# First key pair computed chunk by chunk from small pieces, two-unit boundaries, and new instruction lists, in an eight-core decoder layer

## The chip, the cores and the metric

The kernel runs as one program on the 8 cores of one Trainium2 chip. Each core has TensorE (PE in the profile), VectorE (DVE), ScalarE (ACT), GpSimd (POOL) and SyncE (SP, which here only issues DMAs). The metric is the device time of the slowest core in microseconds. The profile shows one execution, on the slowest core.

## The reference, cut to what matters

One layer of a decoder for a prompt of 1024 tokens and 8 sample tokens, D_MODEL 1024, 8 heads with two 64-wide maps each:

```python
h = _rms_norm(x, g_mix);  z = h @ w_in            # u 512 | q 1024 | k 1024 | v 1024 | gates 2048
q, k = _rope(...), _rope(...)
o = softmax(q1 k1) v - lam * softmax(q2 k2) v      # causal, per-head RMSNorm afterwards
merged = gate_pool * (pool_mixer(u) @ w_pool_proj) + gate_attn * (o @ w_attn_proj)
x = x + merged @ w_o
x = x + square(relu(_rms_norm(x, g_mlp) @ w_up)) @ w_down
y = _rms_norm(x, g_final)
```

Each core owns 128 prompt tokens and one sample token; it makes the keys of all 1024 tokens for itself.

## The kernel before

**Numbers in two parts.** Every fp32 operand is split into a high part (ScalarE: a copy to a rounded type) and a low part (VectorE: the original minus the high part). A product is three runs of matmuls: high by high, low by high, high by low. A weight unit is 128 x 1024 (512 KB). `load(j)` on SyncE brings unit j into its slot, ScalarE's `split(j)` writes `w_hi`, VectorE's `split(j)` writes `w_lo`, and TensorE then uses the unit. There are 129 units, and 20 slots that units share; a load waits until the slot's unit before has been used. `slots_of_units` chooses the slots from the order of the work.

**Stages.** `PHASE1`: K (keys of the first head pair, item `("K", 0)`, `first_keys`), Kc (keys of pairs 1 to 3 in three chunks of 342 tokens, `keys(p, c)`), sums and rb (row factors of the norm), u, q, two gates. `PHASE2`: for each head S (scores), T (transposes of the weight map), and for pairs AX (weighted x), V, O. `PHASE3`: rest of the gates, the sample's attention, `grp` and `pool` (pooling branch), `attn`, `wo`, `n2`, `up`, `down`, and `nf` (final norm).

**Order.** Five engines run five straight programs that meet at semaphores. TensorE follows `ITEMS` (the three PHASE lists). ScalarE and VectorE follow `ACT_ITEMS` and `DVE_ITEMS`, lists written out in full. SyncE's queue is the order of the loads, GpSimd's is in the code. An engine whose next instruction waits does nothing behind it. So the place of an item in a list decides what waits for it.

**First stage.** SyncE loads g_mix, the two units of pair 0, x in 8 tiles of 128 input channels (each x tile covers all three token chunks, 128 x 3 x 342, 513 KB), then `x_own` and units 2, 3. For each tile kt ScalarE writes `x_hi` and a square, VectorE `x_lo` and a running sum `x_sum`. `first_keys` runs 18 matmuls for each kt into six banks (two outputs by three chunks) and can finish none of the chunks before the last kt.

**Names used later.** S, T, AX: as above. `rotate(p, c)` (VectorE) applies the rotary tables to a key chunk; `shuffle_keys(p)` and `shuffle_queries` (GpSimd) reorder rows by 8 DMAs each into `k_raw` and `q_raw`; `ksplit` (both engines) makes `k_hi`, `k_lo`; `qsplit` makes `q_hi`, `q_lo`, which S of head 0 needs; `ropes` is the query rotation; `xn` makes `n_hi`, `n_lo` of the normed x, which AX needs and whose loads wait for the keys of pair 3; `sp` is the sample's key product on VectorE with the gathered `k_pages`. `BANKS12` are two PSUM banks that u, q and gate items use in turn.

`wo` and `up` units each need all eight tiles of `m_hl` or `x1_hl`. The unit of n = 0 waits tile by tile in its high by high run (`product(..., ready=...)`), the others follow.

## Time and profile before

| | |
|---|---|
| median of 3 runs | 460.48 us (456.88 to 475.17) |
| the profiled execution | 460.12 us |
| its span on the slowest core (core 2) | 458.3 us |
| spans of the 8 cores | 448.0 to 458.3 us |
| granted TensorE clock, mean by core | 0.958 to 0.982 |
| busy: PE, DVE, ACT, POOL | 410.6 (90%), 373.6 (82%), 274.9 (60%), 65.4 (14%) us |

The busy times overlap; none of the engines is busy throughout. The difference between 460.12 and 458.3 lies outside of the span of the instructions. Matmuls take twice as long while the clock is at the lower of its two levels (granted 0.5 instead of 1.00).

### The profile page before, as it was taken

How to read it: one execution, taken by the hardware profiler on the slowest of the kernel's cores; microseconds unless marked ns; L12 is line 12 of the kernel's file. 1: busy time of each engine (PE TensorE's matmuls, PEld its weight loads, DVE VectorE, ACT ScalarE, POOL GpSimd, SP SyncE). 2: the span in 40 equal slices, each digit the busy share in tenths (PEclk: the TensorE clock that was granted, in tenths of full speed). 3: DMA queues.
4: the chain of work that ended last, by engine and by line, in shares of the span. 5: the costliest groups of instructions: out<-in, count | busy, mean ns of one | idle time of the engine just before them, and what ended most of it. 6: DMA issues, size and time to landing. Idle time of an engine off the chain costs nothing.

```text
span 458.3 us, 8770 instructions; the slowest of 8 cores (448.0 to 458.3 us)
## 1 busy us (share of the span) xinstructions
PE 410.6 (90%) x3494; PEld 360.2 (79%) x3494; DVE 373.6 (82%) x601; ACT 274.9 (60%) x463; POOL 65.4 (14%) x95
## 2 busy tenths in 40 slices
PE   0999999997998579989999888779988999989994
PEld 0888688886876469989899778448987999989994
DVE  2694896677688999889687777968998989979994
ACT  4875341334344959576566333748577889998941
POOL 0001003301230300000000832952011000000000
PEclk9999999998999879999999997989988999999999
DMA  6687318568488902150410678918999999999901
GB/s 182 226 289 205 101 51 224 152 202 231 111 266 260 284 22 94 37 194 1 162 71 19 202 272 241 280 46 238 333 318 340 282 328 334 341 313 317 340 14 46
DMA packets 30760, 91.29 MB, mean 199 GB/s; under 512 B 5120, under 2 KB 9728, under 8 KB 30592
## 3 DMA queue, kind: packets, MB, share of 16 engines
q1 hardware_dynamic: 27296, 80.16, 55.2%
q0 software_dynamic: 3424, 10.59, 7.8%
q8 instruction: 27, 0.44, 0.4%
q14 instruction: 13, 0.11, 0.1%
HBM read 83.81 MB, written 2.19 MB: 188 GB/s over the span
## 4 chain that ended last, share of the span: by engine, by line
PE 27%; issue 24%; DVE 11%; ACT 3%; DMA 2%; POOL 2%; DVEq 0%; POOLq 0%; ACTq 0%
PE ps L742 16%; PE ps L752 8%; DVE w_lo L1325 3%; DMA k_pages<-in_cache_k,page_x 2%; PE ps L938 2%; POOL o_rstd L1837 1%; DVE k_pages L1573 1%; ACT n_hi L1127 1%; POOL k_pages L1889 1%; ACT w_hi L1070 1%; PE ps L1001 1%; DVE prob L1519 1%; DVE o_diag L1627 0%; DVE ax L1556 0%; DVE x_hl L1357 0%
## 5 line engine op out<-in xcount | busy, mean ns | idle before, releaser
L1325 DVE TENSOR_TENSOR w_lo<-w_raw,w_hi 128x1024 bf16<-128x1024 f32 x129 | 151.2, 1218 | 11.7 <-ACT w_hi L1070 11.2
L1070 ACT ACTIVATE w_hi<-w_raw 128x1024 fp32r<-128x1024 f32 x129 | 129.0, 1047 | 40.5 <-DMA w_raw<-in_w_units 40.5
L797 PE MATMUL ps<-x_hi,w_hi 128*128 128x342 f32 x144 | 64.5, 448 | 2.9 <-issue 2.9
L1078 ACT ACTIVATE low<-ps 128x130 f32<-128x130 f32 (+1 forms) x60 | 16.1, 276 | 58.6 <-PE ps L752 58.3
L742 PE MATMUL ps<-h_own,w_hi 128*128 128x260 f32 x288 | 47.1, 309 | 0.7 <-DVE gates L1333 0.7
L799 PE MATMUL ps<-x_hi,w_lo 128*128 128x342 bf16 x144 | 47.6, 331 | 0.0
L798 PE MATMUL ps<-x_lo,w_hi 128*128 128x342 f32 x144 | 46.4, 322 | 0.0
L887 PE MATMUL ps<-weightsT,n_hi 128*128 128x512 f32 (+7 forms) x256 | 44.5, 316 | 0.4 <-DVE ax L1556 0.2
L742 PEld LDWEIGHTS ps<-h_own,w_hi 128*128 128x128 f32 x288 | 39.9, 202 | 4.9 <-issue 4.1
L887 PEld LDWEIGHTS ps<-weightsT,n_hi 128*128 128x128 f32 x256 | 39.5, 189 | 3.8 <-issue 1.2
L742 PE MATMUL ps<-x_hl,w_hi 128*128 128x260 f32 x256 | 40.0, 297 | 1.6 <-DVE x_hl L1357 1.6
L742 PE MATMUL ps<-ff_hl,w_hi 128*128 128x260 f32 x256 | 38.4, 292 | 1.3 <-ACT w_hi L1070 1.3
L742 PEld LDWEIGHTS ps<-x_hl,w_hi 128*128 128x128 f32 x256 | 33.4, 191 | 2.2 <-DVE x_hl L1357 2.0
L742 PEld LDWEIGHTS ps<-ff_hl,w_hi 128*128 128x128 f32 x256 | 32.5, 189 | 1.5 <-issue 1.5
L797 PEld LDWEIGHTS ps<-x_hi,w_hi 128*128 128x128 f32 x144 | 29.4, 204 | 3.1 <-issue 3.0
L799 PEld LDWEIGHTS ps<-x_hi,w_lo 128*128 128x128 bf16 x144 | 14.1, 98 | 17.9 <-issue 1.0
L798 PEld LDWEIGHTS ps<-x_lo,w_hi 128*128 128x128 f32 x144 | 27.7, 193 | 0.0
L752 PE MATMUL ps<-h_own,w_lo 128*128 128x130 bf16 x288 | 23.7, 224 | 2.4 <-DVE w_lo L1325 2.4
L1817 POOL DMA_DIRECT2D k_raw<-k_rot x32 | 15.8, 503 | 61.4 <-DVE k_rot L1455 61.4
L1078 ACT ACTIVATE low<-ps,g_mix 128x256 f32<-128x256 f32 x32 | 14.6, 467 | 15.6 <-PE ps L892 15.5
L892 PE MATMUL ps<-weightsT,n_lo 128*128 128x256 bf16 (+7 forms) x256 | 22.4, 228 | 0.3 <-DVE n_lo L1503 0.3
L1519 DVE CUSTOM_DVE_ANT_0 prob<-ps,mask 128x1024 f32<-128x1024 f32 x16 | 18.9, 1221 | 3.7 <-PE ps L858 3.6
(249 smaller groups left out, 779.0 us busy)
## 6 DMA issues: line engine op xcount, KB each, us to landing
w_raw<-in_w_units SPq DMA_DIRECT2D x128, 512.0 KB, 8.5
x_raw<-in_x_keys_t SPq DMA_DIRECT2D x8, 513.0 KB, 13.8
k_raw<-k_rot POOLq DMA_DIRECT2D x32, 128.2 KB, 5.2
...
q_raw<-q_r POOLq DMA_DIRECT2D x8, 65.0 KB, 4.8
```

Of the source, the lines that this page charges most:

```text
L742: pe.matmul(out, w_hi[s_][:, w], moving(i), start=start and i == 0, stop=False)
L752: mm = pe.matmul(out[:, 0:n], w_lo[s_][:, w], top(moving(i)[:, 0:n]), start=False, stop=stop and i == kts - 1)
L797: pe.matmul(out, w_hi[s_][:, w], x_hi[:, c, kt], start=kt == 0, stop=False)
L798: pe.matmul(out, w_hi[s_][:, w], x_lo[:, c, kt], start=False, stop=False)
L799: mm = pe.matmul(out, w_lo[s_][:, w], top(x_hi[:, c, kt]), start=False, stop=kt == KT - 1)
L887: pe.matmul(out[:, :, RUN * kt:], n_hi[:, kt, d], at_hl[:, :, a0:a1], start=kt == 0, stop=False)
L892: mm = pe.matmul(out[:, 0:2, RUN * kt:], n_lo[:, kt, d], top(at_hl[:, 0:2, a0:a1]), start=False, stop=kt == KT - 1)
L1070: act.activation(w_hi[SLOT[j]][:, 0:n], w_raw[SLOT[j]][:, 0:n], ACT.Copy).then_inc(s_whi, 1)
L1078: act.activation(low_of(u, n), lo_part(u, n), ACT.Copy, scale=scale).then_inc(s_low, 1)
L1325: dve.tensor_tensor(w_lo[s_][:, 0:n], w_raw[s_][:, 0:n], w_hi[s_][:, 0:n].bitcast(F32), ALU.subtract).then_inc(s_wlo, 1)
L1519: dve.tensor_tensor_reduce(prob[:, i % 4], src, mask[:], -SCALE, 3.0e38, ALU.add, ALU.min, nbias[:, i % 4:i % 4 + 1]).then_inc(s_max, 1)
L1817: pool.dma_start(k_raw[dst, 2 * p + hh], k_rot[p][src, x]).then_inc(s_shuf[p], 16)
```

## The change

- **First key pair.** x is laid out by chunk. The two units' weights come in 4 pieces of 256 columns (each of both units), x's first chunk in 4 pieces beside them, the other two chunks in halves. `first_split` and `x` items now work on pieces and on (chunk, kt). `first_keys` finishes one chunk after the other, and its matmuls come 6 to a kt. Squares have buffers of their own for each (chunk, kt), which partly lie in slots 14 and 15, so the first loads of these slots wait for the sums.
- **Boundary pairs.** `boundary_pair` runs tiles 0 to 5 of units 0 and 1 of `wo` (and of `up`), high and low, and only then tiles 6 and 7 of both.
- **Outputs.** `outputs(h)` waits for `ax_hl` tile pair by tile pair for even h.
- **Lists.** `PHASE1`, `PHASE2`, `PHASE3`, `ACT_ITEMS` and `DVE_ITEMS` are new; with the first, the slots of many units change.

```diff
-PHASE1 = [("K", 0), ("sums",), ("Kc", 1, 0), ("rb",), ("Kc", 1, 1), ("Kc", 1, 2), ("u", 0), ("Kc", 2, 0), ("u", 1), ("u", 2),
-    ("Kc", 2, 1), ("u", 3), ("q", 0), ("q", 1), ("Kc", 2, 2), ("q", 2), ("q", 3), ("q", 4), ("Kc", 3, 0), ("q", 5), ("q", 6),
-    ("q", 7), ("Kc", 3, 1), ("gate", 1), ("Kc", 3, 2), ("gate", 2)]
+PHASE1 = [("K", 0), ("Kc", 1, 0), ("sums",), ("Kc", 1, 1), ("rb",), ("Kc", 1, 2), ("Kc", 2, 0), ("Kc", 2, 1), ("u", 0),
+    ("u", 1), ("q", 0), ("u", 2), ("u", 3), ("q", 1), ("q", 2), ("Kc", 2, 2), ("q", 3), ("Kc", 3, 0), ("q", 4), ("q", 5),
+    ("q", 6), ("q", 7), ("Kc", 3, 1), ("gate", 1), ("Kc", 3, 2), ("gate", 2)]
...
-            load(0)
-            load(1)
-            sp.dma_start(x_raw[:, :, 0], t_in["x_keys_t"][0]).then_inc(s_xin[0], 16)
+            for i in range(PIECES):
+                cols = slice(2 * i * P, 2 * i * P + 2 * P)
+                sp.dma_start(w01_raw[:, :, UNIT:][:, :, cols], t_in["w_units"][0:2, :, cols].rearrange("u p n -> p u n")).then_inc(
+                    s_first[i], 16)
+                sp.dma_start(x_raw[:, 0, 2 * i:2 * i + 2], t_in["x_keys_t"][0, i]).then_inc(s_xin[0][i], 16)
+            for c in range(1, NC):
+                for i in range(2):
+                    sp.dma_start(x_raw[:, c, 4 * i:4 * i + 4].rearrange("p (a k) n -> p a k n", a=2),
+                                 t_in["x_keys_t"][c, 2 * i:2 * i + 2].rearrange("a p k n -> p a k n")).then_inc(s_xin[c][i], 16)
             sp.dma_start(ident[:], t_in["c_ident"]).then_inc(s_ident, 16)
-            for kt in range(1, KT):
-                sp.dma_start(x_raw[:, :, kt], t_in["x_keys_t"][kt]).then_inc(s_xin[kt], 16)
...
+                for c in range(NC):
+                    outs = [(ab, ps[:, 2 * c + ab, 0:CH]) for ab in range(2)]
+                    for kt in range(KT):
+                        w = slice(kt * P, (kt + 1) * P)
+                        if c == 0 and kt % 2 == 0:
+                            pe.wait_ge(s_fhi, kt // 2 + 1)
+                        pe.wait_ge(s_xhi[c], kt + 1)
+                        for ab, out in outs:
+                            pe.matmul(out, w_hi[SLOT[ab]][:, w], x_hi[:, c, kt], start=kt == 0, stop=False)
...
+            def boundary_pair(items, moving, ready, per, early_kts):
+
+                js = [UNIT_NO[item] for item in items]
+                for half in (range(early_kts), range(early_kts, KT)):
+                    for item, j in zip(items, js):
...
-                pe.wait_ge(s_axlo, PAIRS * (h // 2 + 1))
                 bank_free(("O", h))
-                product(("O", h), j, lambda kt: flat2(ax_hl[:, kt, h % 2]), P, KT).then_inc(s_use, 1)
+                product(("O", h), j, lambda kt: flat2(ax_hl[:, kt, h % 2]), P, KT, ready=s_axlo if h % 2 == 0 else None, per=2,
+                        base=PAIRS * (h // 2)).then_inc(s_use, 1)
```

The order on SyncE in phase 1, around the last loads of `PHASE1` that meet the keys of pair 3. Before (`w_raw_N` is a slot; `k_products` counts finished key chunks, `product_ready` other items; the first two rows are units A and B of key pair 3, into w_raw_181 and w_raw_177):

```order
37 L658 DMA w_raw_181<-in_w_units 128x1024 [waits product_ready]
38 L658 DMA w_raw_177<-in_w_units 128x1024 [waits k_products]
39 L658 DMA w_raw_192<-in_w_units 128x1024 [waits k_products]
40 L658 DMA w_raw_178<-in_w_units 128x1024 [waits product_ready]
41 L658 DMA w_raw_179<-in_w_units 128x1024 [waits product_ready]
```

And now (units A and B of key pair 3 go into w_raw_178 and w_raw_179):

```order
38 L687 DMA w_raw<-in_w_units 128x1024 [waits product_ready] x2
39 L687 DMA w_raw_178<-in_w_units 128x1024 [waits product_ready]
40 L687 DMA w_raw_179<-in_w_units 128x1024 [waits product_ready]
41 L687 DMA w_raw<-in_w_units 128x1024 [waits product_ready]
42 L687 DMA w_raw_180<-in_w_units 128x1024 [waits k_products]
43 L687 DMA w_raw_191<-in_w_units 128x1024 [waits k_products]
```

Before, unit B of pair 3 could not be loaded until the last chunk of key pair 2 was done. Now both units wait for a `u` unit (2 and 3), and only `q` 5 and 6 for that chunk.

VectorE around the last queries. Before:

```order
108 L1333 TENSOR_TENSOR q_r<-ps,low 128x130 x3
109 L1448 TENSOR_TENSOR k_t<-ps,cos_k 128x684
110 L1449 TENSOR_TENSOR k_t<-ps,sin_k 128x684
111 L1454 TENSOR_TENSOR k_rot_125<-k_t 128x342
112 L1455 TENSOR_TENSOR k_rot_125<-k_t 128x342
113 L1333 TENSOR_TENSOR q_r<-ps,low 128x130 x2
114 L1470 TENSOR_TENSOR k_t<-q_r,cos_o 128x260
```

And now:

```order
127 L1402 TENSOR_TENSOR q_r<-ps,low 128x130
128 L1394 TENSOR_TENSOR w_lo<-w_raw,w_hi 128x1024
129 L1402 TENSOR_TENSOR q_r<-ps,low 128x130
130 L1422 TENSOR_TENSOR k_lo<-k_raw,k_hi 128x1024 x2
131 L1402 TENSOR_TENSOR q_r<-ps,low 128x130 x2
132 L1547 TENSOR_TENSOR k_t<-q_r,cos_o 128x260
```

The splits of keys 0 and 1 (`k_lo`), which stood behind the query rotation, now stand ahead of the last two queries and of the rotation.

TensorE where `attn` ends and `wo` begins. Before:

```order
1297 L742 MATMUL ps<-o_hl,w_hi_174 128x260 x8
1298 L752 MATMUL ps<-o_hl,w_lo_214 128x130 x8
1299 L742 MATMUL ps<-m_hl,w_hi_175 128x260 x8
1300 L752 MATMUL ps<-m_hl,w_lo_215 128x130 x8
1301 L742 MATMUL ps<-m_hl,w_hi_169 128x260 x8
1302 L752 MATMUL ps<-m_hl,w_lo_209 128x130 x8
```

And now:

```order
1227 L883 MATMUL ps<-m_hl,w_hi_176 128x260 x6
1228 L887 MATMUL ps<-m_hl,w_lo_212 128x130 x6
1229 L883 MATMUL ps<-m_hl,w_hi_170 128x260 x6
1230 L887 MATMUL ps<-m_hl,w_lo_206 128x130 x6
1231 L883 MATMUL ps<-m_hl,w_hi_176 128x260 x2
1232 L887 MATMUL ps<-m_hl,w_lo_212 128x130 x2
1233 L883 MATMUL ps<-m_hl,w_hi_170 128x260 x2
1234 L887 MATMUL ps<-m_hl,w_lo_206 128x130 x2
```

The last two tiles of both units now come behind 24 matmuls that need only the first six.

## Rows read from the trace of the kernel before

**Rows 1.** Who TensorE waited for: us in total, times, longest us.
```profile
PE ps L770 <- ACT x_hi L1197: 11.7, 1, 11.7
PE ps L858 <- DVE k_lo L1353: 3.9, 1, 3.9
PE ps L742 <- DVE v_own L1333: 3.1, 1, 3.1
PE ps L797 <- issue: 2.9, 1, 2.9
PE ps L742 <- issue: 2.8, 1, 2.8
...
PE ps L742 <- DVE m_hl L1353: 1.8, 1, 1.8
PE ps L742 <- DVE x_hl L1357: 1.6, 2, 1.4
...
PE ps L742 <- ACT w_hi L1070: 1.3, 1, 1.3
```

**Rows 2.** Stretches: us, busy by engine, granted clock, DMA share, GB/s.
```profile
4.00:8.00 4.00, 0.00 (x0) 0.00 (x0) 0.00 (x0) 0.95 (x1) 0.00 (x0) 1.00 0.86 279
12.00:16.00 4.00, 4.00 (x15) 3.08 (x15) 2.10 (x2) 3.13 (x4) 0.00 (x0) 1.00 0.60 222
26.00:32.00 6.00, 6.00 (x41) 5.04 (x40) 5.90 (x6) 5.01 (x6) 0.00 (x0) 1.00 0.99 342
112.00:115.50 3.50, 3.50 (x15) 2.55 (x14) 3.46 (x6) 1.83 (x3) 2.13 (x5) 0.52 0.82 260
...
144.00:172.90 28.90, 20.68 (x143) 16.52 (x143) 28.67 (x48) 20.40 (x38) 4.49 (x9) 0.82 0.59 167
...
334.00:337.50 3.50, 3.49 (x20) 3.29 (x21) 3.50 (x4) 3.28 (x4) 0.00 (x0) 0.51 1.00 316
350.00:353.50 3.50, 3.50 (x27) 3.28 (x28) 3.50 (x5) 3.50 (x5) 0.00 (x0) 0.65 1.03 390
```
The engines stand in the order PE, PEld, DVE, ACT, POOL.

**Rows 3.** Timeline of the first stage: start, us, engine, instructions, [idle before].
```profile
10.43 1.15 ACT L1197 ACTIVATE x_hi<-x_raw,g_mix 128x1026 fp32r<-128x1026 f32 x1 [0.64 <-DMA x_raw<-in_x_keys_t]
...
11.73 2.05 PE L770 MATMUL ps<-x_hi,w_hi 128*128 128x342 f32 x6 [11.73 <-ACT x_hi L1197]
...
35.42 1.23 PE L777 MATMUL ps<-x_lo,w_hi 128*128 128x342 f32 x6
```

**Rows 4.** Timeline of ScalarE where the down stage begins.
```profile
406.86 0.37 ACT L1169 ACTIVATE low<-ps 128x260 f32<-128x260 f32 x1
```

**Rows 5.** Timeline: a narrow instruction of VectorE.
```profile
136.26 0.52 DVE L1454 TENSOR_TENSOR k_rot<-k_t 128x342 f32<-128x342 f32 x1
```

**Rows 6.** Timeline of VectorE: eight splits while the pooling windows are made.
```profile
293.20 8.62 DVE L1325 TENSOR_TENSOR w_lo<-w_raw,w_hi 128x512 bf16<-128x512 f32 x8
```

**Rows 7.** Timeline of TensorE: one whole unit and the start of the next.
```profile
421.56 1.20 PE L742 MATMUL ps<-ff_hl,w_hi 128*128 128x260 f32 x8
...
423.05 1.20 PE L742 MATMUL ps<-ff_hl,w_hi 128*128 128x260 f32 x8
```

**Rows 8.** Timeline: the first scores (S of head 0) on TensorE.
```profile
144.03 0.50 PE L858 MATMUL ps<-k_hi,q_hi 64*128 64x512 f32 x2 [1.09 <-issue]
```

**Rows 9.** Timeline of GpSimd: the shuffles of key pair 2 and of the queries.
```profile
113.37 3.89 POOL L1817 DMA_DIRECT2D k_raw<-k_rot  x8 [18.64 <-DVE k_rot L1455]
...
130.14 4.37 POOL L1828 DMA_DIRECT2D q_raw<-q_r  x8 [12.32 <-DVE q_r L1475]
```

**Rows 10.** DMA issues: engine, count, KB each, median us from issue to landing.
```profile
x_raw<-in_x_keys_t SPq DMA_DIRECT2D x8, 513.0 KB, 13.8
k_raw<-k_rot POOLq DMA_DIRECT2D x32, 128.2 KB, 5.2
...
cos_o<-in_c_cos_own SPq DMA_DIRECT2D x1, 65.0 KB, 19.2
```

**Rows 11.** Timeline of GpSimd while the pooling windows are made.
```profile
293.14 9.00 POOL L1859 TENSOR_TENSOR pooled<-window_a,inv_n 128x128 f32<-128x128 f32 x1
```

More of the change, by code:

```diff
@@ L168, in v_unit @@
     return UNIT_NO[("V", h)]
-SIDE = [("split", 0), ("split", 1), ("x", 0), ("x", 1)]
-for kt_ in range(2, KT):
-    SIDE += [("xsum", kt_ - 1), ("x", kt_)]
-SIDE += [("xsum", KT - 1), ("hsum",), ("split", 2), ("split", 3), ("kept", 0, 0), ("var",), ("kept", 0, 1), ("kept", 0, 2),
+PIECES = KT // 2
+SIDE = []
+for c_ in range(NC):
+    for kt_ in range(KT):
+        SIDE += [("first", kt_ // 2)] * (c_ == 0 and kt_ % 2 == 0) + [("x", c_, kt_)] + [("xsum", c_ - 1, kt_)] * (c_ > 0 and kt_ > 0)
+SIDE += [("xsum", NC - 1, kt_) for kt_ in range(1, KT)]
+SIDE += [("hsum",), ("split", 2), ("split", 3), ("kept", 0, 0), ("kept", 0, 1), ("var",), ("kept", 0, 2),
          ("diag",), ("split", 4), ("kept", 1, 0), ("tables",), ("hsc", 0), ("h", 0), ("hsc", 1), ("split", 5), ("h", 1), ("rotate", 0, 0),
@@ L212 @@
 SIDE3_FROM = ahead_
-ACT_KINDS = ("gate", "split", "x", "h", "kept", "hsum", "q", "V", "O", "u", "kout", "lambdas", "qsplit", "ksplit", "khi", "ksmp", "xn",
+ACT_KINDS = ("first", "gate", "split", "x", "h", "kept", "hsum", "q", "V", "O", "u", "kout", "lambdas", "qsplit", "ksplit", "khi", "ksmp", "xn",
              "exp", "map", "ax", "axs", "osq")
-DVE_KINDS = ("gate", "split", "x", "h", "q", "xsum", "hsum", "var", "diag", "tables", "rotate", "u", "ropes", "lambdas", "qsplit",
+DVE_KINDS = ("first", "gate", "split", "x", "h", "q", "xsum", "hsum", "var", "diag", "tables", "rotate", "u", "ropes", "lambdas", "qsplit",
              "ksplit", "klo", "xn", "mask", "coef", "comb", "map", "ax", "axs", "V", "O", "qdiag", "sp", "hsc", "ovar", "odg", "oinv")
@@ L479, in decoder_layer @@
               put("k_rot3", [P, 2, NK], F32, a)[0]]
+    t, b = put("x_sq1", [P, 6, CH], F32, a)
+    assert b <= (a + 2 * NK * 4 + 31) // 32 * 32
+    x_sq += [t[:, i] for i in range(6)]
     a += (2 * NK * 4 + 31) // 32 * 32
@@ L721, in bank_free @@
                     return
+                early.add(g)
                 if BANK_BEFORE[g] is not None:
@@ L731, in top, with product @@
                 return b16[:, 1::2] if len(t.shape) == 2 else b16[:, :, 1::2]
-            def product(u, j, moving, n, kts, first=0, start=True, stop=True, ready=None, per=1):
+            def product(u, j, moving, n, kts, first=0, start=True, stop=True, ready=None, per=1, base=0):
                 s_ = SLOT[j]
@@ L806, in square_sums @@
                 pe.wait_ge(s_ones, 1)
-                pe.wait_ge(s_xs, KT - 1)
+                for c in range(NC):
+                    pe.wait_ge(s_xs[c], KT - 1)
                 pe.wait_ge(s_hs, 1)
@@ L1053, in _ @@
                     simple(item, lambda kt: flat2(o_hl[:, kt]))
+                elif kind in ("wo", "up") and item[1] < 2:
+                    if item[1] == 0:
+                        pair = (item, (kind, 1))
+                        if kind == "wo":
+                            boundary_pair(pair, lambda kt: flat2(m_hl[:, kt]), s_mlo, 2, KT - 2)
+                        else:
+                            boundary_pair(pair, lambda kt: flat2(x1_hl[:, kt]), s_x1lo, 1, KT - 2)
                 elif kind == "wo":
```

318 lines of the change are left out of this document (179 added, 139 removed), and 29 rows, old and new, of tables (ACT_ITEMS, DVE_ITEMS, PHASE2).

## The prediction

> **What bounds the kernel now.** I read the spans of the cores, then whom TensorE waits for [rows 1], then the timeline around each of these waits, and the stretches with their granted clock [rows 2]. TensorE is the engine to follow: it is busy for 410.6 of the 458.3 us, and where it idles another engine is late. The reader should see three things. The longest wait, 11.7 us, is the start: no matmul runs before both units of the first pair and the first x tile have arrived and been split. The next ones, 1.3 to 3.9 us each, stand at the changes of stage. And a wait of this size costs more than its length, because the granted clock is at its lower level afterwards: 0.52 of full speed in the 3.5 us from 112.0, behind the 2.9 us wait of L797; 0.51 in the 3.5 us from 334.0, behind the 1.8 us wait for m_hl [rows 1, 2]. At half speed for 3.5 us TensorE loses about 3.5 x 0.5 = 1.7 us.
>
> One stretch is not TensorE's: from S of head 0 to the first weighted x (144.0 to 172.9) VectorE is busy for 28.67 of 28.90 us and TensorE for 20.68 [rows 2]. There VectorE's work sets the time.
>
> **The start.** Before, the first matmul ran at 11.73 and the last of K began at 35.42 and ended at 36.65, so K took 24.9 us on TensorE without a gap [rows 3]. The change leaves the 144 matmuls and takes less data ahead of them. The first two pieces hold 256 KB of weights and 342 KB of x, 0.61 million bytes, where before 1.57 million (two units and an x tile) had to arrive by 10.43 [rows 3]. The queues moved 279 GB/s from 4 to 8 us [rows 2], so 0.61 million bytes need 2.2 us from 4.0. To 6.2 I add 1.2 us, by which the old 1.57 million were late (4.0 + 5.6 = 9.6 against 10.43) and some more for narrower rows: the x piece is there at 7.5. A third of the 1.15 us `x_hi` is about 0.45 us on ScalarE (the 260-wide one is 0.37 us [rows 4]). TensorE starts at about 8.0, 3.7 us sooner. This holds at the end of K only if the feeders keep up:
> - DMA: a pair of pieces takes 2.75 us at the 222 GB/s of the old x tiles, which had rows of 1368 B, and 1.8 us at the 342 GB/s of wide rows [rows 2]. The new rows are 1 KB and 2736 B; I take 2.4 us. The four pairs are there at 14.7, the halves of the other chunks (0.70 million bytes, 2.3 us each) by 23.9, `x_own` and units 2 and 3 by 31.
> - ScalarE: 4 weight pieces of 0.6 us and 24 pairs of `x_hi` and square of 0.45 + 0.45 us make 24.0 us, from 6.4 with 1 us of waiting to 31.5.
> - VectorE: 24 `x_lo` and 12 of the 21 sums of 0.52 us [rows 5], 4 pieces of 0.75 us by their width, and two whole splits of 1.1 us [rows 6] that its list puts ahead of the last two `x_lo`: 23.9 us, from 7.7 to about 32.
> - TensorE: 8.0 + 24.9 = 32.9.
>
> All end within 1.5 us of each other, TensorE last: **-3.7 us**, with bounds of -4.5 (feeders all hidden, start at 7.2) and +0.9 (below).
>
> **Phase 1.** The 2.9 us wait of L797 is chunk 0 of key pair 3. One of its units sat in a slot that the last chunk of pair 2 set free, with only three queries (1.5 us each [rows 7]) between; load, split and split took longer. Now both units take slots that u 2 and u 3 free, with q 1, q 2, a key chunk (some 8 us, a third of K) and q 3 between. The wait goes, and the lower clock behind it: 2.9 + 1.6 = **-4.5 us**. The loads that now wait for the chunk (q 5 and q 6) have a key chunk and q 3 and q 4 ahead, about 10 us. The sums move behind a key chunk; on VectorE they are done at 38.4, the chunk at 41. Loads of slots 14 and 15 wait for these sums, and behind them in SyncE's queue stand the small tables and u 1; all are needed at 60 us or later. These are nothing. If TensorE kept waiting there as before, the term would be 0.
>
> **Queries and first scores.** S of head 0 began at 144.03 because its queries go through GpSimd's shuffle, issued from 130.14, and two splits after it [rows 8, 9]. VectorE's list now has `ksplit` 0 and 1 ahead of q 6, q 7 and the rotation. They need the shuffle of key pair 2. Shifted by 8.2, that chunk of keys ends at about 100.9 (one query more ahead of it), the rotation at 103.6, the eight issues take 3.9 [rows 9], landing 5.2 [rows 10], the splits on both engines 3.5: 116.2. The last query leaves TensorE at 116. So S comes at about 136, with the same small wait. Nothing is added at a landing of 5.2 us; beyond some 6 us each microsecond counts.
>
> **From S to the weighted x.** The items between `qsplit` and the last `xn` are the same 29 us of VectorE, except that one split moved ahead of them and one behind. But the gate evacuations now stand behind a rotation (four instructions, about 2.5 us), and T 0 ahead of gate 4, so TensorE waits longer in one piece, its clock falls, and its slower scores make VectorE wait in turn. S of head 1 at half speed takes 1.5 us more, and gate 5 and T 1 ahead of `map` 1 about 1.5. Between 0 and 4 I take **+2.0 us**.
>
> **The middle.** AX 0 to AX 2 with their V and O keep their work. Scores 4 and 6 come earlier; I count 0.
>
> **Output 6.** The 3.1 us wait ahead of O 6 [rows 1] is for `ax_hl`. VectorE works there on the gathered pages (`sp`), and GpSimd's gather isn't moved. Six high matmuls can now run in the wait (0.9 us), but a third `sp` (two wide instructions, 2.2 us by [rows 6]) stands ahead of the last `ax` items. These cancel: 0, between -1.5 and +1.5.
>
> **Phase 3, to attn.** The 2.8 us ahead of `grp` (the L742 wait by "issue" [rows 1]) end with the pooling windows on GpSimd. One multiplication of them took 9.00 us, and VectorE ran eight splits without a pause in the same 8.6 us [rows 6, 11]. The new list spreads these. That can free 3 us at `grp`; but `o_hl` on ScalarE now stands behind three splits, a sigmoid and two evacuations, and VectorE's behind four splits and `pool` 2. I work out the same time for `attn` 0 within 1 us, so 0, and keep -4 as a rival.
>
> **Boundary pairs.** At `wo`, behind the last `m_hl` stood 2 high and 8 low matmuls and a whole unit, 2.2 us at full clock (a unit is 1.5 us, a high matmul 0.13, a low one 0.06 [rows 7]); now 4 and 4, 0.8 us: -1.4. The 24 matmuls pulled ahead (2.8 us) cover the 1.8 us wait, so the lower clock behind it goes too: -1.7. ScalarE's list has two splits more ahead of the last `m_hl`: +0.6. **-2.5 us.** At `up` -1.4 and most of the clock's 3.5 x 0.35 = 1.2 [rows 2]: **-2.4 us.** If these waits stay, both are 0.
>
> **Down.** The 1.3 us wait behind the last `up` [rows 1] is ff_hl: ScalarE took the last low part only at 406.86, behind seven splits [rows 4]. The new list has four there: **-1.3 us**.
>
> **The sum.** -3.7 - 4.5 + 2.0 - 2.5 - 2.4 - 1.3 = -12.4. Against the profiled execution's own 460.1 (span 458.3; the median of the runs is 460.5) this gives **447.7 us**, 0.972 of the time before. About 2%, 9.2 us, is what a measurement of this kernel can tell from no change.
>
> **The rivals.**
> - **A, the pieces are slow.** At 222 GB/s a pair takes 2.75 us and a half 3.15: x ends at 28.4, units 2 and 3 at 35, and ScalarE, whose list has their splits ahead of the last two x tiles, lets K end at 37.5. That is +0.9 instead of -3.7: 452.3. For it speaks that narrow rows moved at 222 GB/s with the DMA engines only 0.60 busy [rows 2]; against it, that the new x rows are twice as wide.
>  The Trainium skill (DMA: Bandwidth & Descriptors, Measured) says to batch DMAs to 1 MiB or more, and gives 2.0 us fixed beside bytes over 436 GB/s; eight pieces in turn would then take about 21 us, and the sum would be some 458. The x tiles landed 13.8 us after issue [rows 10], and yet K used eight of them in 24.9 us: they overlapped, which speaks against such a sum. I give it 0.02, out of A's chance.
> - **B, a shuffle ahead of the queries lands late** (slower than before). Everything behind `ksplit` 0 on VectorE waits, the query rotation first. The price is one for one beyond 6 us; from 6 + 12.4 = 18.4 us the change is a loss. The cosine table took 19.2 us to land in a full queue [rows 10]: +13, 461. Against it: shuffles took 5.2 in the median.
> - **C, GpSimd is freed.** `grp` and with it `attn` come 4 us sooner: 443.7. The Trainium skill (GPSIMD Engine Reference, Specifications) says that GpSimd's SBUF interfaces are shared with VectorE; by it this gain is more than a coincidence of [rows 6] with [rows 11].
> - **D, new waits for old at the boundaries.** If the lists, not the pairs, decide when `m_hl` and `x1_hl` come, both -2.5 and -2.4 go: 452.6. This is also the case in which the boundary code does not do what it says.
>
> **How the numbers follow.** Forecast 0.45 (444 to 452), A 0.15, B 0.15 (mostly 452 to 457; 0.04 of it above 460), C 0.15, D 0.10. A range of 440 to 457 leaves out about 2 in 10. Under 451.3 lie the forecast, C and a few of the others: 0.62. Slower by over 2%, 469.7, needs B and more: 0.03. The rest is 0.35.
>
> **What the changed profile would show.** First matmul near 8 us and chunk 2 of K done near 33; no gap ahead of key pair 3; S of head 0 near 136 and the weighted x near 166; no wait of 1 us at `wo` and `up`, and full clock there. The prediction is wrong if VectorE is idle behind `ksplit` 0, if the first x pieces land after 9, or if TensorE has new waits of 2 us in the middle.

## The result

The change made the kernel slower. The changed kernel took 465.4 us in the median of four runs (464.9 to 467.0), the kernel before 459.4 on the same chip (456.9 to 475.2); the ratio is 1.018 with a 95% interval of 1.013 to 1.023. So it is slower beyond the interval, but whether by 2% these runs do not tell. The forecast was 447.7 us, with 440 to 457 as its range: a gain of 12.4 us, where 6 us were lost by the medians and 8 us by the ratio. A later measurement gave 1.018 again (e14). In some executions of any of these kernels half of the cores run at a lower clock and some per cent longer; the ratios leave these out, and so do the times of e5 to e14 below, but on the chip of e1 to e4 nearly every execution was like that, the kernel before too (467.5 us), and on the chip of e5 to e8 the kernel before has only one other (456.8 us).

All cores became slower, by 2.5 us (core 0) to 13.6 us (core 4). The cores' spans lay between 448.0 and 458.3 us before, and lie between 458.4 and 462.9 now. The spans of cores differ by more than some of the effects here, so I first give, for each kernel, when an item starts on TensorE, as the median over the eight cores of the profiled execution, read from each core's timeline. The last two columns are worked out: the time from S 0 to the first weighted x, and from `wo` 0 to `up` 0.

```
us             K end    S 0    T 0   AX 0    qbc   attn     wo     up   down   span  S..AX wo..up
before          36.3  141.3  154.7  168.3  250.6  315.0  326.9  341.7  394.6  452.1   27.0   14.8
changed         38.2  147.3  165.6  177.3  258.6  322.7  334.7  350.3  402.4  458.9   30.0   15.6
```

Core 2 alone, the core of [rows 1 to 11], shows the same: S 0 at 148.20 (before 144.03 [rows 8]), a span of 462.9 (458.3). Whom its TensorE waited for now, with the us in total, the times and the longest:

```profile
PE ps L806 <- ACT x_hi L1264: 11.4, 2, 8.8
PE ps L930 <- DVE prob L1609: 5.6, 1, 5.6
PE ps L776 <- DVE gates L1402: 3.1, 1, 3.1
PE ps L916 <- issue: 2.5, 1, 2.5
...
PE ps L883 <- DVE m_hl L1422: 1.8, 1, 1.8
```

The start is 8.8 us instead of 11.7, and the 2.9 us of L797 are gone [rows 1], as forecast. New are 2.6 us more for `x_hi`, 5.6 us ahead of T 0 and 3.1 us for the gates. By the table AX 0 is 9.0 us late and the end 6.8 us, so the place to look is ahead of AX 0. Three groups of rows tell what happens.

**The end of the first pair.** The timeline of ScalarE, then that of TensorE, on core 2 (start, us, engine, instruction, [idle before]):

```profile
29.21 0.47 ACT L1152 ACTIVATE x_sq<-x_raw 128x342 f32<-128x342 f32 x1
32.34 1.06 ACT L1135 ACTIVATE w_hi<-w_raw 128x1024 fp32r<-128x1024 f32 x1 [2.66 <-DMA w_raw<-in_w_units]
33.67 1.06 ACT L1135 ACTIVATE w_hi<-w_raw 128x1024 fp32r<-128x1024 f32 x1 [0.27 <-DMA w_raw<-in_w_units]
34.63 0.56 ACT L1264 ACTIVATE x_hi<-x_raw,g_mix 128x342 fp32r<-128x342 f32 x1
...
8.80 0.91 PE L806 MATMUL ps<-x_hi,w_hi 128*128 128x342 f32 x2 [8.80 <-ACT x_hi L1264]
...
35.25 0.63 PE L806 MATMUL ps<-x_hi,w_hi 128*128 128x342 f32 x2 [2.63 <-ACT x_hi L1264]
...
38.21 0.97 PE L813 MATMUL ps<-x_lo,w_hi 128*128 128x342 f32 x2
```

ScalarE's list has the splits of units 2 and 3 ahead of the last two x tiles. It had the x in hand and waited 2.66 us for a weight. TensorE idled 2.63 us for it, and did the last two tiles at the lower level of its clock, 1.2 GHz. These are the stretches (us, busy by engine as in [rows 2], granted clock, DMA share, GB/s):

```profile
34.00:36.00 2.00, 0.75 (x4) 0.47 (x4) 1.90 (x3) 2.00 (x5) 0.00 (x0) 0.91 0.63 245
36.00:38.00 2.00, 1.95 (x7) 1.24 (x6) 1.04 (x2) 2.00 (x5) 0.00 (x0) 0.50 0.23 92
...
50.00:52.00 2.00, 2.00 (x9) 1.47 (x8) 0.62 (x1) 1.35 (x2) 1.28 (x1) 0.50 1.03 284
```

The clock fell a second time behind the sums, twenty matmuls of one column each. Before, the same sums followed the first pair and the clock stayed at 1.00 there on this core. Over the eight cores it fell to 0.50 within 5 us of the sums' start on three cores before and on seven now, so the sums alone do not decide it, and what does stays open.

The wait of 2.63 us is 0.4 to 3.5 us on the other cores. Core 4 has the 0.4 us, and its first pair ended at 35.3, yet its S 0 came at 147.1, no earlier than on the others: what is won at the first pair need not reach S 0.

**The queries.** ScalarE, VectorE, GpSimd, TensorE and SyncE on core 2, in that order:

```profile
124.93 2.01 ACT L1190 ACTIVATE k_hi<-k_raw 128x1024 fp32r<-128x1024 f32 x2 [2.42 <-DMA k_raw<-k_rot]
...
145.58 0.22 ACT L1178 ACTIVATE q_smp<-q_raw 128x8 f32<-128x8 f32 x1 [11.39 <-DMA q_raw<-q_r]
...
126.02 2.36 DVE L1422 TENSOR_TENSOR k_lo<-k_raw,k_hi 128x1024 fp32r<-128x1024 f32 x2 [2.02 <-ACT k_hi L1190]
128.30 0.48 DVE L1402 TENSOR_TENSOR q_r<-ps,low 128x130 f32<-128x130 f32 x2
...
146.86 1.24 DVE L1422 TENSOR_TENSOR q_lo<-q_raw,q_hi 128x1040 fp32r<-128x1040 f32 x1 [5.11 <-ACT q_hi L1179]
...
113.56 3.88 POOL L1896 DMA_DIRECT2D k_raw<-k_rot  x8 [2.85 <-DVE k_rot L1532]
...
133.72 4.36 POOL L1907 DMA_DIRECT2D q_raw<-q_r  x8 [10.68 <-DVE q_r L1552]
...
148.20 0.77 PE L916 MATMUL ps<-k_hi,q_hi 64*128 64x512 f32 x2 [2.54 <-issue]
...
136.49 0.33 SPq L687 DMA_DIRECT2D w_raw<-in_w_units  x1
136.86 0.92 SPq L722 DMA_DIRECT2D n_raw<-in_x_keys_n  x2
```

The last query left TensorE at 125.8, but VectorE took it up at 128.30, behind the two key rows. The rotation follows, the shuffle is issued at 133.72 (130.14 before [rows 9]), and q_smp comes 11.9 us later. S 0 starts when `q_lo` ends. The wait that the profile calls "issue" is this one. It is 1.8 us in the median of the cores (0.1 to 2.5), so that is all that earlier queries alone could give at S 0.

**Behind S 0.** VectorE comes to this stretch late, since it waited 5.1 us for the queries. Its list then has a split, a piece of `n_lo` and the last rotation ahead of the evacuations of two gates, and TensorE needs these banks for its next gates. Two of VectorE's waits and one of TensorE's on core 2:

```profile
148.87 1.23 DVE L1394 TENSOR_TENSOR w_lo<-w_raw,w_hi 128x1024 bf16<-128x1024 f32 x1 [0.77 <-ACT w_hi L1135]
...
154.18 1.31 PE L776 MATMUL ps<-h_own,w_hi 128*128 128x260 f32 x8 [3.08 <-DVE gates L1402]
...
160.64 1.22 DVE L1596 CUSTOM_DVE_ANT_0 prob<-ps,mask 128x1024 f32<-128x1024 f32 x1 [1.79 <-PE ps L916]
```

TensorE waits for the gates (4.3 us in the median of the cores), so S 1 is late, and VectorE waits for its scores (2.5 us in the median). From S 0 to AX 0 VectorE idles 3.5 us now and idled 0.2 us before (medians), which is the 3.0 us by which this stretch grew. So T 0 comes 18.3 us after S 0 (medians), where it took 13.4.

### The profile page after: what moved, and what is told of

Read it like the earlier page. It is cut to its first block, busy times and chain, and to the rows that moved or that the text cites. A ratio compares the mean times of both kernels' runs of the same rounds, so it can differ in the third digit from the quotient of the medians.

```text
span 462.9 us, 8873 instructions; the slowest of 8 cores (458.4 to 462.9 us)
## 1 busy us (share of the span) xinstructions
PE 414.1 (89%) x3494; PEld 359.0 (78%) x3494; DVE 377.5 (82%) x633; ACT 277.9 (60%) x497; POOL 57.4 (12%) x95
## 4 chain that ended last, share of the span: by engine, by line
PE 37%; DVE 18%; issue 4%; DMA 3%; ACT 3%; DVEq 0%; ACTq 0%
PE ps L776 12%; DVE w_lo L1394 8%; PE ps L945 7%; PE ps L786 6%; DMA w_raw<-in_w_units 3%; PE ps L950 3%; PE ps L916 2%; PE ps L996 2%; ACT w_hi L1135 2%; PE ps L930 1%; DVE ff_y L1412 1%; PE ps L883 1%; DVE n_lo L1580 1%; DVE ax_hl L1422 1%; PE ps L970 1%
## 5 line engine op out<-in xcount | busy, mean ns | idle before, releaser
L1394 DVE TENSOR_TENSOR w_lo<-w_raw,w_hi 128x1024 bf16<-128x1024 f32 x127 | 149.6, 1218 | 9.2 <-ACT w_hi L1135 8.7
L1135 ACT ACTIVATE w_hi<-w_raw 128x1024 fp32r<-128x1024 f32 x127 | 127.3, 1048 | 46.3 <-DMA w_raw<-in_w_units 46.2
L832 PE MATMUL ps<-x_hi,w_hi 128*128 128x342 f32 x144 | 64.6, 449 | 0.0
L945 PEld LDWEIGHTS ps<-weightsT,n_hi 128*128 128x128 f32 x256 | 39.5, 189 | 5.4 <-DVE gates L1402 1.7
L776 PE MATMUL ps<-x_hl,w_hi 128*128 128x260 f32 x240 | 36.1, 293 | 0.0
L776 PEld LDWEIGHTS ps<-x_hl,w_hi 128*128 128x128 f32 x240 | 30.5, 188 | 0.0
L786 PE MATMUL ps<-h_own,w_lo 128*128 128x130 bf16 x288 | 24.9, 231 | 1.1 <-DVE w_lo L1394 1.1
L806 PE MATMUL ps<-x_hi,w_hi 128*128 128x342 f32 x48 | 12.6, 345 | 11.4 <-ACT x_hi L1264 11.4
```

The costliest lines, as they stand in the source:

```text
L776: pe.matmul(out, w_hi[s_][:, w], moving(i), start=start and i == 0, stop=False)
L786: mm = pe.matmul(out[:, 0:n], w_lo[s_][:, w], top(moving(i)[:, 0:n]), start=False, stop=stop and i == kts - 1)
L806: pe.matmul(out, w_hi[SLOT[ab]][:, w], x_hi[:, c, kt], start=kt == 0, stop=False)
L832: pe.matmul(out, w_hi[s_][:, w], x_hi[:, c, kt], start=kt == 0, stop=False)
L945: pe.matmul(out[:, :, RUN * kt:], n_hi[:, kt, d], at_hl[:, :, a0:a1], start=kt == 0, stop=False)
L1135: act.activation(w_hi[SLOT[j]][:, 0:n], w_raw[SLOT[j]][:, 0:n], ACT.Copy).then_inc(s_whi, 1)
```

## The experiments

All ratios are to the kernel before, measured beside it on the same chip. Of e1 to e4 I use places in the trace more than times, and e1 and e2 were measured again as e9 and e10. Three profiles of the changed kernel itself (the first, e5, e14) put S 0 at 147.3, 146.9 and 146.2 in the median of the cores, so half a microsecond there is not told from nothing.

**e1 and e9: the splits of units 2 and 3 behind the last x tiles.**

```diff
-    ("x", 2, 4), ("x", 2, 5), ("split", 2), ("split", 3), ("x", 2, 6), ("x", 2, 7),
+    ("x", 2, 4), ("x", 2, 5), ("x", 2, 6), ("x", 2, 7), ("split", 2), ("split", 3),
```

(in both lists).

> The changed kernel with one edit: in ScalarE's and VectorE's lists the splits of units 2 and 3 stand behind the last two tiles of x (chunk 2, tiles 6 and 7) instead of ahead of them. Theory A (the loss begins at the end of the first stage): ScalarE waited 2.66 us for unit 2 at 29.7 with two x tiles behind it, PE stood 2.63 us before 35.25, and the clock was 0.50 at 36 to 38 and at 50 to 52. Without it the first key pair ends near 34.4 instead of 39.2, S 0 starts near 143.5 instead of 148.2 and the time is about 460 to 461. Theory B (the first stage's delay is made up for anyway, since the queries' shuffle and the weights' loads set the start of S 0): S 0 stays within 1 us of 148.2 and the time at 464 to 466.

> The kernel of e1_splits again (the changed kernel with splits 2 and 3 behind the last x tiles, nothing else), since the chip of its first run had one die at a low clock for the kernel before too. Theory A (the two list edits add, each about half of the 5.5 us that e6_both_lists gained): S 0 starts 2 us earlier than in the changed kernel (medians of the eight cores, 147.3 there), 13 us or more still lie between it and T 0 (18.3 us there), and the time is 462 to 464, a ratio near 1.012. Theory B (only the key rows' splits matter): within 1 us of the changed kernel, a ratio near 1.018.

e1 took 470.4 us beside 467.5; e9 465.1 us, a ratio of 1.0148 (1.0129 to 1.0166). In e9 the pair ended at 34.9 instead of 38.2, and yet S 0 started at 146.7. What was won at the first pair was gone by S 0: 1 to 2 us into a new wait for the unit that had now been split later (2.0 us for `w_lo` at L835 on core 0), the rest into the queries, which the key rows still held up. Theory A of e9 was wrong on S 0 (0.6 us earlier, not 2), and the ratio lies halfway between the two theories: 0.0028 (1.3 us) under that of the changed kernel, with intervals that overlap. That the edit by itself gains anything is not shown.

**e2 and e10: the splits of key rows 0 and 1 behind the queries.**

```diff
-    ("q", 4), ("q", 5), ("ksplit", 0), ("ksplit", 1), ("q", 6), ("q", 7),
+    ("q", 4), ("q", 5), ("q", 6), ("q", 7), ("ksplit", 0), ("ksplit", 1),
```

(ScalarE; on VectorE they stand behind `ropes`).

> The changed kernel with one edit: both lists take the splits of key rows 0 and 1 behind the queries (ScalarE behind q 7, VectorE behind the queries' rotation) instead of ahead of q 6. Theory A (they hold the queries up): ScalarE waited 2.42 us for k_raw at 124.93 and VectorE began the rotation at 128.9, 2.5 us after it could have; the queries' shuffle is issued at 131.5 instead of 133.7, S 0 starts near 146 and the time is about 463. Theory B (not on the path): the splits then come late for S 0 by as much, S 0 stays at 148 and the time is 465, or 466 if they delay it.

> The kernel of e2_ksplits again (the changed kernel with the splits of key rows 0 and 1 behind the queries). Theory A (VectorE's work behind the queries' split, the last key rotation and three pieces of x rows among it, is what T 0 waits for): S 0 starts 2 us earlier, T 0 follows 14 us behind it instead of 18 us, and the time is 3 to 5 us under the changed kernel, a ratio of 1.007 to 1.012. Theory B (S 0 alone gains): T 0 still 18 us behind S 0, the time 2 us under it, a ratio near 1.014.

e2 took 468.0 us; e10 462.3 us, a ratio of 1.0079 (1.0055 to 1.0103): about half of the loss. Theory A of e10 holds in the part on T 0 (13.8 us behind S 0 instead of 18.3) and in the time; S 0 itself started only 0.5 us earlier, since now TensorE got there late, its first pair having ended at 39.5: on none of the eight cores does it wait ahead of S 0, and from the key chunk behind the last query to S 0 it takes 19.9 us, with 22.0 in the changed kernel and 18.8 before. On core 0, GpSimd, ScalarE and SyncE:

```profile
131.34 4.36 POOL L1910 DMA_DIRECT2D q_raw<-q_r  x8 [10.67 <-DVE q_r L1555]
...
138.48 0.22 ACT L1181 ACTIVATE q_smp<-q_raw 128x8 f32<-128x8 f32 x1 [2.85 <-DMA q_raw<-q_r]
...
136.39 0.33 SPq L690 DMA_DIRECT2D w_raw<-in_w_units  x1
```

The shuffle needed 7.1 us here, from its first issue to q_smp (7.1 to 9.2 on the eight cores), against 10.4 to 12.0 on all cores of the changed kernel. All eight transfers were issued (by 135.7) before SyncE sent the next 1.5 MB. e13 follows this up. In the kernel before SyncE sent them in the midst as well, and the shuffle took 9.7 to 11.3 us. So a part of what e10 wins is not an undoing of the change, but a collision that both kernels had.

**e3: the kernel before with the boundary pairs alone.**

```diff
+                elif kind in ("wo", "up") and item[1] < 2:
+                    if item[1] == 0:
...
+                            boundary_pair(pair, lambda kt: flat2(m_hl[:, kt]), s_mlo, 2, KT - 2)
...
+                            boundary_pair(pair, lambda kt: flat2(x1_hl[:, kt]), s_x1lo, 1, KT - 2)
```

> The kernel before with the boundary pairs alone (wo 0 with wo 1 and up 0 with up 1, the last two of eight tiles held back), orders and lists untouched. Theory A (the predicted terms hold with the lists of before): the waits of 1.85 us ahead of wo 0 and 1.41 us ahead of up 0 go, the clock stays at 1.00 there, and the time is 455 to 457. Theory B (the third of four pieces is as late as the fourth, so the wait only moves into the pair): a wait of over 1 us stays at each boundary, the time is 459 to 461.

467.3 us beside 467.5: nothing that can be told. From `wo` 0 to `up` 0 it is 13.8 us instead of 14.8, so the `wo` pair pays 1.0 us with the old lists. At `up` a wait stays (0.89 us for `x_hl` on core 5) and another one is new: 1.65 us for `w_lo`, since a pair needs both units' rests at once and VectorE's list has the second one late.

**e4: the changed kernel with all orders of before.** PE's three phases and both lists as before, from the end of the x tiles on.

```diff
-PHASE1 = [("K", 0), ("Kc", 1, 0), ("sums",), ("Kc", 1, 1), ("rb",), ("Kc", 1, 2), ("Kc", 2, 0), ("Kc", 2, 1), ("u", 0),
+PHASE1 = [("K", 0), ("sums",), ("Kc", 1, 0), ("rb",), ("Kc", 1, 1), ("Kc", 1, 2), ("u", 0), ("Kc", 2, 0), ("u", 1), ("u", 2),
```

> The changed kernel with the orders of before: PE's three phases as before, and ScalarE's and VectorE's lists as before from the end of the x tiles on (splits 2 and 3 behind all x tiles). New are the first stage, the boundary pairs and the output units' early start alone. Theory A (the loss is in the orders and lists, the first stage itself gains a little): the first key pair ends near 34.5, against 36.6 before, and the time is 455 to 458. Theory B (the first stage and the boundary pairs lose by themselves, by small pieces of weights that land slowly and by squares' places): the time is 462 to 466.

477.7 us beside 467.5, the slowest of all, and neither theory had named why. TensorE on core 2:

```profile
330.07 0.83 PE L890 MATMUL ps<-m_hl,w_lo 128*128 128x130 bf16 x6 [2.98 <-DVE w_lo L1397]
...
349.55 0.83 PE L890 MATMUL ps<-x_hl,w_lo 128*128 128x130 bf16 x6 [3.95 <-DVE w_lo L1397]
```

The changed program counts splits from unit 2 on, so unit j's rest is there at count j - 1, but `boundary_pair` waits for j + 1, the rest of the unit two further on. In the changed kernel's own lists that one is done by then, and the count costs nothing; with the old lists it costs twice 3 to 4 us.

**e5: the changed kernel on the next chip, as reference.**

> The changed kernel once more, as the reference on the chip of the next three. In its first measurement it took 1.018 times the kernel before; both theories expect that ratio again, 1.013 to 1.023, and PE's waits at the same places (2.6 us before the last two x tiles, about 3 us for the gates after S 0, 5.6 us for T 0).

465.3 us (463.3 to 470.1). The places are those of the first run: K end 38.3, S 0 146.9, T 0 165.0, span 459.9 (medians). The ratio can't be given, with one time of the kernel before to compare.

**e6: both edits of lists together.**

> The changed kernel with both edits of lists at once: splits 2 and 3 behind the last x tiles, and the splits of key rows 0 and 1 behind the queries. Theory A (two delays in a row on the path to S 0, which add): 6 to 8 us under the changed kernel on the same chip, a ratio to the kernel before near 1.003. Theory B (they overlap, since the shuffle of the queries has to wait for PE's queries or for VectorE's rotation, whichever is later): 3 to 5 us under the changed kernel, a ratio near 1.008. Both leave the 5.6 us ahead of T 0 and the 2 to 4 us for the gates.

458.7 us, 6.6 us under e5 on the same chip. With e5 at 1.018 that is a ratio of about 1.003, by way of e5 and so without an interval: most of the excess over the kernel before is gone with two edits of the lists. That is theory A's size. The medians of the cores' spans, 451.4 and 459.9 us, are 8.5 us apart, and the former is the kernel before's (452.1). At S 0 the two edits are not a sum: 0.6 and 0.5 us earlier by one of them (e9, e10), 4.2 us by both.

**e7: e4 with the right count.**

```diff
-                            pe.wait_ge(s_wlo, j + 1)
+                            pe.wait_ge(s_wlo, j - 1)
```

> The kernel of e4_oldorders with one edit: the boundary pairs wait for the rests of their own units (count j - 1) instead of those of the unit two further on (j + 1), which cost PE 2.98 us at 330.07 and 3.95 us at 349.55 there on core 2. Theory A (all of e4's loss is this count): the two waits go, the time falls by 6 to 8 us to a ratio of 0.99 to 1.005 to the kernel before. Theory B (the old lists simply have these splits late): under 3 us, since a wait for the unit's own rest stays.

462.7 us, 2.6 us under e5. Beside the kernel before e4 stood at 1.022 (477.7 beside 467.5) and this one stands at about 1.012 by way of e5: the count cost some 4 us, less than theory A had it. From `wo` to `up` 13.8 us as in e3. The two waits went (0.35 us for `m_hl` is left at 334.01 on core 2), and at `up` 1.66 us for `w_lo` stay. But the kernel isn't fast, for a reason of its own: the sums stand directly behind the first pair there, and TensorE waited 4.55 us for `halo_sum` at 39.04 on core 2, since the small squares' sums are done behind the x tiles now. S 0 came at 147.7. The new first stage needs a chunk of keys ahead of the sums, as the change has it.

**e8: e6 with phases 2 and 3 as before, and the right count.** Lists from the first softmax on as before.

> The changed kernel with both edits of lists of e6, the count j - 1, and PE's phases 2 and 3 and the lists from the first softmax on as before. Theory A (the new order of phase 2, T 0 ahead of gate 4, costs the 5.6 us wait ahead of T 0 and about 3 us net up to the first weighted x): 2 to 4 us under e6, a ratio of 0.995 to 1.0. Theory B (VectorE bounds that stretch in either order): within 1.5 us of e6.

461.8 us, 3.1 us over e6, so theory A was wrong. From S 0 to AX 0 the new order takes 26.8 us in e6, the old one 27.0 before and 26.6 in e7 (and 30.1 in e8, whose lists are joined in the midst of this stretch): the order itself costs nothing there, although T 0 waits 5.6 us with the new one and hardly at all with the old. That wait isn't a loss; it is VectorE's stretch seen from TensorE. From AX 0 to the q broadcast the new order is the better one, 80.9 us against 82.0 to 82.4. Phase 3's old lists are better from `wo` to `up`, 13.8 against 15.5 us. From the q broadcast to `attn` it is 62.2 against 63.3 us, but the same old lists gave 64.4 before and 64.0 in e7, so nothing can be told there.

**e11: e6 with units 2 and 3 loaded ahead of the own columns of x.**

```diff
-            sp.dma_start(x_own[:], t_in["x_own_t"]).then_inc(s_xown, 16)
             load(2)
             load(3)
+            sp.dma_start(x_own[:], t_in["x_own_t"]).then_inc(s_xown, 16)
```

> The kernel of e6_both_lists with the loads of units 2 and 3 issued ahead of that of the own columns of x. Theory A (what ate the first stage's gain in e6 is the wait for these two units behind the first key pair, 1.2 to 1.9 us on its cores): the wait goes, S 0 starts 1 to 2 us earlier, the time is 1 to 2 us under e6's ratio of about 1.002, so 0.998 to 1.000. Theory B (the own columns land later and their squares hold the sums up by as much): no gain or a loss of up to 2 us, with a wait of 1 to 3 us ahead of the sums.

457.6 us, a ratio of 0.9986 (0.995 to 1.002), where e6 is near 1.003 by way of e5, on another chip. The wait behind the first pair went (0.3 us is left), the sums came 1.2 us earlier, but S 0 at 143.0 stayed where it was (143.1). So the wait is shown to be the loads' order; that its end is a gain in time is not.

**e12: e11 with phase 3 as before**, the right count, and VectorE's splits 65 and 66 behind `wo` 3.

> The kernel of e11_early_load with phase 3 and its lists as in the kernel before, the boundary pairs waiting for their own units' rests (count j - 1), and VectorE's splits 65 and 66 behind wo 3. Theory A (the old lists let the wo boundary pay: 13.8 us from wo 0 to up 0 in e7 and e8 against 15.5 in e6, and 1 us from the q broadcast to attn 0): 2 to 3 us under e11, a ratio of 0.992 to 0.996, the fastest of all. Theory B (phase 3 ends with the weights' landing, so gains at the boundaries are given back before the end): within 1 us of e11.

456.0 us, a ratio of 0.9942 (0.991 to 0.997): faster than the kernel before by 0.6%, beyond the interval but under what 2% would tell, and the fastest of all. Theory A holds in the ratio, and 1.6 us under e11 instead of 2 to 3. From `wo` to `up` 13.8 us, `attn` at 311.3 (315.0 before). TensorE at the `wo` boundary, on core 3:

```profile
331.90 0.51 PE L886 MATMUL ps<-m_hl,w_hi 128*128 128x260 f32 x2 [0.40 <-DVE m_hl L1425]
```

**e13: the changed kernel with the loads held behind the queries' shuffle.**

```diff
                 sp.dma_start(n_raw[:, kt], t_in["x_keys_n"][kt]).then_inc(s_nin[kt], 16)
+                if kt == 2:
+                    sp.wait_ge(s_qshuf, 8 * 16)
                 if kt in (0, 2, 4, 6):
```

> The changed kernel with one more wait: SyncE holds the load of the unit after the third piece of x rows, and with it the fourth and fifth piece (1.5 MB in three transfers), until the queries' shuffle has landed. Theory A (the queries land late because these three transfers are issued in the midst of the eight of the shuffle): from the shuffle's first issue to ScalarE's q_smp the changed kernel takes 11 us; here 7 to 8 us, S 0 starts 2 to 4 us earlier, and the time is 1 to 4 us under the changed kernel. Theory B (the eight transfers are slow by themselves): the 11 us stay, the held pieces land 6 us later, and the time is 0 to 3 us over the changed kernel.

> The changed kernel, as the reference of e13_hold on the same chip: a ratio of 1.013 to 1.023 to the kernel before, and 11 us from the queries' shuffle to q_smp.

e14: 467.1 us, a ratio of 1.0183 (1.0121 to 1.0244), the second ratio of the change. e13: 466.2 us, 1.0134 (1.0059 to 1.0208). Core 5 of both, on which the shuffle was issued at the same time: first e14 (GpSimd, SyncE, ScalarE, TensorE), then e13.

```profile
132.23 4.35 POOL L1907 DMA_DIRECT2D q_raw<-q_r  x8 [12.13 <-DVE q_r L1552]
...
135.00 0.33 SPq L687 DMA_DIRECT2D w_raw<-in_w_units  x1
...
143.16 0.22 ACT L1178 ACTIVATE q_smp<-q_raw 128x8 f32<-128x8 f32 x1 [10.51 <-DMA q_raw<-q_r]
...
145.78 0.50 PE L916 MATMUL ps<-k_hi,q_hi 64*128 64x512 f32 x2
```

```profile
132.32 4.36 POOL L1909 DMA_DIRECT2D q_raw<-q_r  x8 [10.78 <-DVE q_r L1554]
...
139.71 0.33 SPq L687 DMA_DIRECT2D w_raw<-in_w_units  x1
...
139.72 0.22 ACT L1180 ACTIVATE q_smp<-q_raw 128x8 f32<-128x8 f32 x1 [5.78 <-DMA q_raw<-q_r]
...
144.20 0.51 PE L918 MATMUL ps<-k_hi,q_hi 64*128 64x512 f32 x2
```

Over the eight cores the shuffle took 7.4 us in the median, against 10.9 in e14. The ranges over the cores do not meet (6.6 to 9.1 and 10.4 to 12.0). The collision is shown: three transfers of 512 KB, issued in the midst of eight of 65 KB, make these 3.5 us later. S 0 gained only 0.5 us of it in the median, because TensorE's own work ahead of S 0 ended no earlier: it no longer waits there on any core. And VectorE got new waits for old: it waits 0.6 us for the queries instead of 4.2, but then for the split of the unit whose load was held, 2.1 us on core 5, and the waits for the gates and for S 1 stay (4.3 and 2.2 us in the median). The time is unchanged within its interval. The Trainium skill (DMA: Bandwidth & Descriptors, Queues, rings and completion order) says that each DMA engine takes the queues with work in turns, a packet at a time; by that the small transfers of GpSimd's queue are slowed by SyncE's, not shut out, with which 10.9 against 7.4 us agrees.

The table again, for the kernels that carry the argument (medians over eight cores):

```
us             K end    S 0    T 0   AX 0    qbc   attn     wo     up   down   span  S..AX wo..up
e9              34.9  146.7  165.0  176.7  257.7  325.9  338.1  352.4  405.6  462.1   30.0   14.3
e10             39.5  146.8  160.6  172.3  253.2  317.8  329.8  345.0  397.8  454.4   25.5   15.2
e6              34.6  143.1  158.1  169.9  250.8  314.1  326.1  341.6  394.8  451.4   26.8   15.5
e7              34.1  147.7  160.2  174.3  256.3  320.3  332.3  346.1  400.6  457.8   26.6   13.8
e8              34.1  142.2  156.9  172.3  254.7  316.9  328.9  342.7  396.4  453.6   30.1   13.8
e11             34.6  143.0  157.8  169.5  250.2  314.7  326.7  343.8  395.6  452.1   26.5   17.1
e12             34.8  142.3  156.1  167.9  248.8  311.3  323.3  337.1  391.1  448.4   25.6   13.8
```

## Why the prediction was wrong

**The start, -3.7: wrong.** K was to end at 32.9 and ended at 39.2 on core 2 (36.65 before): +2.5. Of the miss of 6.3, about 3.3 to 3.6 are the two splits ahead of the last x tiles (K end 38.2 in the changed kernel, 34.6 to 34.9 in e6 and e9, by the medians). VectorE's sum had these splits as work that lasts 2.2 us, ScalarE's left them out; neither took them as a place where a list stands still, although my own sum put the two units at 31 us. The time at which an item ahead in the list can start has to be compared, not only the work. Rival A had just this mechanism (K end 37.5), with a chance of 0.15. The rest, 2.7 us on this core, lies ahead of that: TensorE started at 8.8 instead of 8.0, and needed 10.1 us for the first eight tiles instead of 8.3. There ScalarE sets the pace: an `x_hi` and its square took 0.85 us together, and a piece of weights 0.52 more for every two tiles, 1.1 us a tile. The prediction had 0.45 + 0.45 right, but asked only where the total would end.

**Phase 1, -4.5: the wait went, the gain did not come.** On core 2 the 2.9 us of L797 are gone. But the prediction had priced it from that core; on the eight cores of the kernel before this wait was 1.3 to 3.0 us, and only cores 0 and 2 had the lower clock behind it (on core 5 it stayed at 1.00 behind 3.0 us). So the premise that a wait of this size is followed by the lower clock held on two cores of eight. In its place came the lower clock behind the sums, 1.1 us for `q_r`, 1.1 us for `w_lo` and 0.4 us for `u_all`. From the end of K to S 0 the medians are 105.0 us before, 109.1 changed, 108.5 in e6 and 107.5 in e12. These small waits are seen in the profile of e12 (on core 0, 1.2 us for `w_lo`, 0.6 for `u_all`, 0.3 behind the first pair); nobody took them away one by one, so how the 2.5 us that are left divide over them stays open.

**Queries and first scores, 0: wrong, rival B.** The forecast put S 0 at 136 and named the condition: a late landing of the key shuffle stops VectorE ahead of the queries' rotation. It came so. The keys' shuffle was issued at 113.56, not 103.6, and was split on ScalarE 11.4 us later, not 9.1. The 10 us it shares with the last query (125.98 instead of 116), so they open no wait; the 2.3 us do. The prediction took 5.2 us for a landing, the median of 32 transfers [rows 10], though what counts is the last of eight behind 3.9 us of issue. (Its words "shifted by 8.2" do not give its 100.9: in the kernel before this chunk ended at 103.3, ahead of the wait of L797, so only the 3.7 us could shift it, and 103.3 - 3.7 + 1.5 is 101.1. The last query was shifted by the whole 8.2, and that took away the slack.) The queries' own shuffle had the proof in the trace of before: issued at 130.14 [rows 9], and the scores 13.9 us later, at 144.03 [rows 8]. e10 prices the list at about 4.4 us (0.0097 of 459), the avoided collision of the shuffle with it. B was said to lose only beyond 18.4 us; the failing part is that this limit leaned on the 12.4 us of gains ahead of it, of which most did not exist. Without those, any delay ends slower.

**S to the weighted x, +2.0: +3.0.** The chain that the prediction named is in the trace: gate evacuations behind a rotation, TensorE waiting for them (3.1 us on core 2), VectorE waiting for S 1 (1.8 us). What it lacked is the condition. With the same order e6 and e10 take 26.8 and 25.5 us, less than the old order's 27.0, and there VectorE waits 0.25 us for S 1 and TensorE about 1 us for the gates (medians). So the order is not enough; the late queries set the chain off, and the sum had the queries on time.

**The middle and output 6, 0:** from AX 0 to the q broadcast 81.3 us against 82.3, and 80.9 in e6. **Phase 3 to `attn`, 0:** 64.1 against 64.4 us. Rival C came in its mechanism and not in its price. On core 2, the multiplication that took 9.00 us [rows 11], as it is now, and then one of one column in e12, which has the old lists of phase 3, with VectorE beside it:

```profile
301.57 0.46 POOL L1938 TENSOR_TENSOR pooled<-window_a,inv_n 128x128 f32<-128x128 f32 x1
...
283.14 8.25 POOL L1942 TENSOR_TENSOR pooled<-window_a,inv_n 128x1 f32<-128x1 f32 x1
...
283.32 8.02 DVE L1397 TENSOR_TENSOR w_lo<-w_raw,w_hi 128x1024 bf16<-128x1024 f32 x7
```

GpSimd was freed, and the 2.8 us of `grp` are gone. But TensorE has new waits ahead of `attn` on core 2 (1.9 us for `o_hl`, 1.3 us for `merged`, 1.4 us for `o_sq` instead of 0.6), and `attn` comes no earlier. The 4 us of C leaned on nothing else being late.

**The boundaries, -2.5 and -2.4: rival D.** On core 2 1.78 us stay at `wo` (341.36, before 1.8 [rows 1]) and 1.18 us at `up`. The pair can cover only the last two of eight tiles, and the two ahead of them were as late. ScalarE and VectorE on core 2:

```profile
339.38 1.06 ACT L1135 ACTIVATE w_hi<-w_raw 128x1024 fp32r<-128x1024 f32 x1 [0.60 <-DMA w_raw<-in_w_units]
340.34 0.40 ACT L1251 ACTIVATE m_hl<-merged 128x260 fp32r<-128x260 f32 x1
...
338.93 1.22 DVE L1394 TENSOR_TENSOR w_lo<-w_raw,w_hi 128x1024 bf16<-128x1024 f32 x1
...
340.88 0.43 DVE L1422 TENSOR_TENSOR m_hl<-merged,m_hl 128x260 fp32r<-128x260 f32 x1 [0.73 <-ACT m_hl L1251]
```

A split that waits for its weights stands in front of the third piece of `m_hl`. The prediction had counted the splits ahead of the last piece (+0.6) and not those ahead of the last but one. With the old lists the pair does pay, 1.0 us at `wo` instead of 2.5 (e3).

**Down, -1.3: right on core 2** (0.33 us of waiting are left at 415.91, before 1.3 [rows 1]).

In sum: the waits that were to vanish at key pair 3 and at down did, and the start shrank by 2.9 of 3.7 us. The steps that failed are the end of K (-3.7 forecast, +2.5 measured on core 2), the 4.5 us of phase 1, the queries (0 forecast, behind them S 0 at 148.2 instead of 136) and the boundary pairs. In the first, the third and the last of these an engine's list was checked for its amount of work and not for where it blocks.
